# Two gate groups of the differential stage move behind the last row tile's scores

## The chip, the core and the metric

The kernel runs on one core of a Trainium2 chip. The core's engines are TensorE (PE, matrix products; its weight loads are listed as PEld), VectorE (DVE), ScalarE (ACT), GpSimd (POOL) and SyncE (SP, which issues the weight transfers). Each works through its own list of instructions in order and waits on semaphores that the others count up. The metric is the device time of one execution in microseconds, the median of the runs.

## The reference

One block of mixers and then two layers of a second block run over a sequence of 512 rows with 1024 columns. The change lies in one of the four branches of a layer of the second block, differential attention, and in the gates that stand beside it:

```python
def diff_branch(q, k, v, lq1, lk1, lq2, lk2, subln_g, lambda_init):
    ...
    def block(i, qb):
        qpos = (i * BLOCK_Q + jnp.arange(BLOCK_Q)).astype(F32)
        alibi = -slopes[:, None, None] * jnp.abs(qpos[:, None] - kpos[None, :])
        sc = jnp.einsum('bqchd,bkchd->bchqk', qb, k) + alibi[None, None]
        p = jax.nn.softmax(sc, axis=-1)
        a = p[:, 0] - lam * p[:, 1]
        return jnp.einsum('bhqk,bkhv->bqhv', a, v)

    o = sweep_query_blocks(block, q)
    o = rms_norm(o, subln_g) * (1.0 - lambda_init)
    return o.reshape(bsz, s, D_WIDTH).astype(dt)
...
def hybrid_layer(...):
    ...
    g = jax.nn.sigmoid(gl.astype(F32)).reshape(bsz, s, N_BRANCH, D_MODEL)
    merged = (g[:, :, 0] * (y_a @ w_up_a) + g[:, :, 1] * (y_b @ w_up_b)
              + g[:, :, 2] * (y_c @ w_up_c) + g[:, :, 3] * (y_d @ w_up_d))
```

So each of four heads has two softmaxes (components), and their weighted difference multiplies the values. Everything is float32.

## The kernel before

**Dense products.** Every projection is a block of weights, cut into units of two chunks of 128 rows and up to 512 columns. A unit is loaded by SP, ACT copies its high part (L1067, `wH`), DVE subtracts that to get the low part (L1616, `wL`), and PE then runs four groups on it, one for each of four 128-row or 128-column tiles t, each into its own accumulator bank 0 to 3. A group is six matmuls of 512 columns (three products of high and low parts, two chunks; L648 and L651). ACT starts the copy for the next unit when a group with t = 0 stands in its list, DVE the subtraction when one with t = 1 does.

**The differential stage.** It has 32 row tiles in two pairs. In each pair come eight tiles of the first component (tiles 0 to 7, then 16 to 23) and eight of the second (8 to 15, then 24 to 31). The three engines run the same loop over steps s, written out for each; PE's is

```python
for s in range(max(len(items) + 3, len(side))):
    if s < len(items): ...                      # scores of tile s: L776, L777
    if s < len(side) and side[s]:
        group(*side[s])                         # a gate group: L651
    if 2 <= s < len(items) + 2 and weighs(items[s - 2]): ...   # transposes of tile s-2: L796
    if 3 <= s < len(items) + 3 and weighs(items[s - 3]): ...   # product with the values, tile s-3: L807
```

`weighs` holds for the second component alone: a first component's tile has scores, a biased minimum and an exponential, and is then kept; it has no transposes and no product. On DVE a step first scales the product of tile s-4 (L1824, L1831, `ytok`), then adds the bias to tile s and takes its extreme (L1854), then, for the second component, combines tile s-1 with the kept one (L1863, L1864, L1866), in one step of four splits a query and a key into high and low parts (L1783, L1786), and last runs the subtraction L1616 if the step's gate group has t = 1. On ACT a step has the exponential (L1223), the emptying of tile s-2's transposes (L1232), the copy L1067 if the gate group has t = 0, a tanh that empties the gate bank if the group closes a block (L1166), in one step of four three rows for the next query and key (L1186, L1189, L1192), and a square (L1242).

What each waits for: scores wait for the bias of tile s-2 and, in one step of four, for DVE's split rows. Transposes wait for DVE's combination. A product waits for ACT's emptied transposes and for DVE's scaling of the product before it, since both use one bank.

**The gate groups beside it.** The stage's `side` list are the groups of the gate blocks G30 (less its first unit) and G31, 28 in all; the list `DIFF_IDLE` names the steps that get none.

**The drain.** Behind the loop PE transposes head 0 and head 1 of the result (L694) and goes on with block U30, whose first operand is those transposes. Head 0 must be scaled first: ACT loads the table of the square root and takes the roots in step 33 (L1534), behind its emptying of tile 31's transposes, DVE scales (L2503, L2504, L2509) in step 34, PE transposes, ACT empties (L1144), DVE subtracts (L1723).

Of the kernel before, what the change touches and what calls it, by code (L numbers as in the profile page):

```python
# [226 lines left out]
def diff_items():  # L227

    return [dict(kind="diff", h=h, t=t, comp=c, kmax=SEQ, head=h, q=((4 * c + h) // 2, h % 2),
                 k=((4 * c + h) // 2, h % 2), v=(h * P, P), y=h * P)  # L230
            for pair in (0, 2) for c in range(2) for h in (pair, pair + 1) for t in range(NT)]
# [30 lines left out]
def side_groups(gates, drain=None, done=0, idle=()):  # L262

    groups = [(b, i, t) for b in gates for i in range(len(b.units)) for t in range(NT)][NT * done:]
    if drain:
        groups += [(drain, 0, t) for t in range(NT)]
    steps = iter(groups)
    return [None if s in idle else next(steps) for s in range(len(groups) + len(idle))]


DIFF_IDLE = (1, 3, 17, 19)
Y_BANKS = (4, 5, 6, 7)
FOX_IDLE = (1, 5, 9, 13, 17, 21, 25, 29)

# [29 lines left out]
def build(nc, a, out):  # L304
# [8 lines left out]
    with ctx:  # L313
# [310 lines left out]
        def _(pe):  # L624
# [194 lines left out]
            def evacuated(b):  # L819

                for j in range(b.banks):
                    pe.wait_ge(free[j], b.nth[j] + 1)
# [132 lines left out]
            for l in range(DEPTH):  # L955
                L = l + 1

                def B(*names):
                    return [by_name[(L, name)] for name in names]
# [61 lines left out]
                evacuated(B("DV")[0])  # L1021
                softmax(diff_items(), v2, side_groups(B("G30", "G31"), done=1, idle=DIFF_IDLE))
                def head(h):
                    transposes(ytok, (h,), "y_ready", 0, each=1, banks=Y_BANKS)
# [17 lines left out]
        def _(act):  # L1042
# [92 lines left out]
            def hi_chunks(chunks, dst, scale, banks=None, columns=False):  # L1135

                for k in chunks if isinstance(chunks, tuple) else range(chunks):
                    i = n("tp") - 1
                    act.wait_ge(S["tp_done"], i + 1)
                    src = bank[banks[k] if banks else SC + i % TR_BANKS]  # L1140
                    if columns:
                        A(by_column(dst[:, k, :]), column_rows(src[:, :]), ACT.Copy).then_inc(S["tp_hi"], 1)
                    else:
                        A(dst[:, k, :], src[:, :], ACT.Copy, scale=scale(k)).then_inc(S["tp_hi"], 1)  # L1144
# [252 lines left out]
            for l in range(DEPTH):  # L1397
                L = l + 1

                def B(*names):  # L1400
                    return [by_name[(L, name)] for name in names]
# [134 lines left out]
                def drain(s):  # L1536
                    if s == 33:
                        head_roots(slice(0, 3))
                    elif s == 35:
                        hi_chunks((0,), yH, lambda k: g_sub[l], Y_BANKS)  # L1540
                softmax(diff_items(), side_groups(B("G30", "G31"), done=1, idle=DIFF_IDLE), q2, k2, drain)
                hi_chunks((1,), yH, lambda k: g_sub[l], Y_BANKS)
# [45 lines left out]
        def _(dve):  # L1588
# [124 lines left out]
            def lo_chunks(chunks, hi, lo, scale, banks=None, columns=False):  # L1713

                for k in chunks if isinstance(chunks, tuple) else range(chunks):
                    i = n("tp") - 1
                    dve.wait_ge(S["tp_hi"], n("tp_hi"))
                    src = bank[banks[k] if banks else SC + i % TR_BANKS]
                    if columns:
                        V.tensor_tensor(by_column(lo[:, k, :]), column_rows(src[:, :]),  # L1720
                                        by_column(hi[:, k, :].bitcast(F32)), ALU.subtract).then_inc(S["tp_free"], 1)
                        continue
                    V.scalar_tensor_tensor(out=lo[:, k, :], in0=src[:, :], scalar=scale(k),  # L1723
                                           in1=hi[:, k, :].bitcast(F32), op0=ALU.mult, op1=ALU.subtract).then_inc(
                        S["tp_free"], 1)
# [510 lines left out]
            for l in range(DEPTH):  # L2236
                L = l + 1

                def B(*names):
                    return [by_name[(L, name)] for name in names]  # L2240
# [265 lines left out]
                def scaled_head(h):  # L2506
                    z = ytok[:, :, h * P:(h + 1) * P]
                    r = by_head(st32b, slice(h, h + 1)).to_broadcast([P, NT, P])
                    V.tensor_tensor(z, z, r, ALU.mult).then_inc(S["y_ready"], 1)  # L2509

                def drain(s):
# [6 lines left out]
                    elif s == 35:  # L2518
                        scaled_head(2)
                softmax(l, diff_items(), side_groups(B("G30", "G31"), done=1, idle=DIFF_IDLE), q2, k2, drain)  # L2520
                lo_chunks((0,), yH, yL, lambda k: g_sub[l], Y_BANKS)
# [122 lines left out]
```

## Time and profile before

| | us |
|---|---|
| median of 3 runs (2563.37 to 2566.69) | 2566.26 |
| the profiled execution | 2568.43 |
| its span in the profile | 2566.3 |
| PE busy | 2532.4 (99%) |
| DVE busy | 1470.4 (57%) |
| ACT busy | 1095.9 (43%) |

A row of a timeline gives start, duration, engine, line, operation, output<-input and how many instructions are merged; in brackets stands how long the engine had been idle and what ended it. PE's matmuls overlap: a row of 0.39 us can be followed by the next after 0.23, so the distance between starts tells what an instruction costs. The two stages lie at 936 to 1016 us (layer 0) and 2047 to 2127 us (layer 1).

### The profile page before, as it was taken

The page shows a single profiled execution, that of the slowest core. Times are in us where ns is not written, and L with a number is a line of the kernel's source. Part 1 is how long each engine was busy: PE and PEld are TensorE (multiplying, and loading weights), DVE is VectorE, ACT ScalarE, POOL GpSimd, SP SyncE. Part 2 cuts the span into 40 slices and gives each one's busy share as a digit, 9 for nine tenths or more (in the row PEclk, how much of TensorE's full clock was granted, in tenths as well). Part 3 has the DMA queues.
Part 4 walks back from the last instruction along what each step waited for, and adds up shares of the span by engine and source line. Part 5 has one row for each costly group of instructions (what it writes and reads, how often), then busy time and mean ns, then how long its engine had stood idle before and what let it go on. Part 6 is the DMA issues. An engine that isn't in the chain of part 4 may idle for free.

```text
span 2566.3 us, 32954 instructions
## 1 busy us (share of the span) xinstructions
PE 2532.4 (99%) x12666; PEld 2106.0 (82%) x12666; DVE 1470.4 (57%) x2770; ACT 1095.9 (43%) x1927; POOL 44.5 (2%) x76
## 2 busy tenths in 40 slices
PE   8999999999999999999999999999999999999998
PEld 6888887788888888888888787888888887888887
DVE  6765768554546677644444586644447586544445
ACT  3436454333644657332222344335536483422223
POOL 0001000000000000000000000000000000000000
PEclk9998999999999999999999999999999999999999
DMA  4320222122313321233233232233122222333322
GB/s 147 90 67 21 75 83 87 54 82 92 98 58 89 87 89 50 73 116 99 92 97 99 75 99 66 66 99 115 42 93 69 97 72 81 92 99 99 97 93 89
DMA packets 118267, 217.53 MB, mean 85 GB/s; under 512 B 14176, under 2 KB 21648, under 8 KB 118112
## 3 DMA queue, kind: packets, MB, share of 16 engines
q1 hardware_dynamic: 114192, 201.60, 25.2%
q0 software_dynamic: 3776, 13.57, 2.0%
q8 instruction: 102, 1.67, 0.3%
q14 instruction: 53, 0.43, 0.1%
q10 hardware_dynamic: 144, 0.26, 0.0%
HBM read 211.20 MB, written 4.19 MB: 84 GB/s over the span
## 4 chain that ended last, share of the span: by engine, by line
PE 93%; DVE 4%; ACT 2%; issue 1%; DMA 0%; SPq 0%; ACTq 0%; DVEq 0%
PE bank L651 51%; PE bank L648 26%; PE bank L807 5%; PE bank L796 2%; PE bank L776 2%; PE bank L777 2%; PE bank L862 1%; PE bank L844 1%; DVE wL L1616 1%; PE bank L899 1%; PE bank L694 1%; ACT wH L1067 0%; PE bank L834 0%; DMA wraw<-in_w_in_dram 0%; PE bank L708 0%
## 5 line engine op out<-in xcount | busy, mean ns | idle before, releaser
L1616 DVE TENSOR_TENSOR wL<-wraw,wH 128x1024 fp32r<-128x1024 f32 (+1 forms) x388 | 460.2, 1186 | 654.8 <-ACT wH L1067 652.7
L1067 ACT ACTIVATE wH<-wraw 128x1024 fp32r<-128x1024 f32 (+1 forms) x388 | 398.4, 1027 | 893.0 <-PE bank L651 526.8
L651 PE MATMUL bank<-hH,wH 128*128 128x512 f32 x1704 | 686.0, 403 | 3.5 <-DVE wL L1616 2.3
L651 PE MATMUL bank<-hL,wH 128*128 128x512 f32 x1704 | 666.9, 391 | 0.0
L651 PE MATMUL bank<-hH,wL 128*128 128x512 f32 x1704 | 666.1, 391 | 0.0
L651 PEld LDWEIGHTS bank<-hH,wH 128*128 128x128 f32 x1704 | 321.1, 188 | 77.8 <-issue 8.9
L651 PEld LDWEIGHTS bank<-hL,wH 128*128 128x128 f32 x1704 | 321.0, 188 | 70.6 <-issue 7.7
L651 PEld LDWEIGHTS bank<-hH,wL 128*128 128x128 f32 x1704 | 320.6, 188 | 68.6
L648 PE MATMUL bank<-wH,hH 128*128 128x512 f32 (+2 forms) x736 | 283.7, 385 | 0.0
L648 PE MATMUL bank<-wH,hL 128*128 128x512 f32 (+2 forms) x736 | 278.1, 378 | 0.0
L648 PE MATMUL bank<-wL,hH 128*128 128x512 f32 (+2 forms) x736 | 278.0, 378 | 0.0
L807 PE MATMUL bank<-set,sbufPT 128*128 128x64 f32 (+1 forms) x1184 | 158.3, 271 | 4.4 <-DVE ytok L1831 2.3
L648 PEld LDWEIGHTS bank<-wH,hH 128*128 128x128 f32 x736 | 139.4, 189 | 26.7 <-DVE wL L1616 1.7
L648 PEld LDWEIGHTS bank<-wL,hH 128*128 128x128 f32 x736 | 139.0, 189 | 25.8
L648 PEld LDWEIGHTS bank<-wH,hL 128*128 128x128 f32 x736 | 139.3, 189 | 23.6
L807 PEld LDWEIGHTS bank<-set,sbufPT 128*128 128x128 f32 x1184 | 148.7, 193 | 9.5 <-issue 7.4
L648 PE MATMUL bank<-wH,yH 128*128 128x512 f32 x352 | 137.3, 390 | 1.0 <-DVE yL L2546 1.0
L648 PE MATMUL bank<-wL,yH 128*128 128x512 f32 x352 | 137.0, 389 | 0.0
L648 PE MATMUL bank<-wH,yL 128*128 128x512 f32 x352 | 137.0, 389 | 0.0
L1232 ACT ACTIVATE sbufPT<-bank 128x512 f32<-128x512 f32 (+2 forms) x192 | 94.5, 492 | 39.4 <-PE bank L796 38.5
L1824 DVE RECIPROCAL small<-small 128x1 f32<-128x1 f32 x192 | 31.1, 162 | 132.9 <-PE bank L807 131.2
L651 PE MATMUL bank<-yH,wH 128*128 128x512 f32 x256 | 100.4, 392 | 0.9 <-ACT yH L1144 0.5
(341 smaller groups left out, 3137.4 us busy)
## 6 DMA issues: line engine op xcount, KB each, us to landing
wraw<-in_w_in_dram SPq DMA_DIRECT2D x180, 512.0 KB, 3.5
wraw<-in_w_ffn_down_dram SPq DMA_DIRECT2D x44, 512.0 KB, 3.5
wraw<-in_w_ffn_gate_dram SPq DMA_DIRECT2D x40, 512.0 KB, 3.6
wraw<-in_w_ffn_up_dram SPq DMA_DIRECT2D x40, 512.0 KB, 3.6
wraw<-in_w_out_dram SPq DMA_DIRECT2D x24, 512.0 KB, 3.5
wraw<-in_w_up_a_dram SPq DMA_DIRECT2D x8, 512.0 KB, 3.5
wraw<-in_w_up_b_dram SPq DMA_DIRECT2D x8, 512.0 KB, 3.6
wraw<-in_w_up_c_dram SPq DMA_DIRECT2D x8, 512.0 KB, 3.5
```

The source lines that it names most:

```text
L648: mm = pe.matmul(bank[t][:, 0:b.cols], act_part[:, k, t * P:(t + 1) * P], w_part[:, kk, :], start=first, stop=last)
L651: mm = pe.matmul(bank[b.bank0 + t][:, :], w_part[:, kk, t * P:(t + 1) * P], act_part[:, k, :], start=first, stop=last)
L694: mm = pe.transpose(dst[:, t * P:(t + 1) * P], src[:, t, k * P:(k + 1) * P], ident[:, :])
L776: pe.matmul(dst[:, 0:kmax], q_split[slot][:, tok], k_twice[slot][:, keys], start=True, stop=False)
L777: mm = pe.matmul(dst[:, 0:kmax], q_split[slot][:, tok], k_low[slot][:, keys], start=False, stop=kind != "fox")
L796: mm = pe.transpose(bank[TP][:, c * P:(c + 1) * P], sbufS[:, y % 3, c * P:(c + 1) * P], ident[:, :])
L807: mm = pe.matmul(bank[PV][:, 0:w], sbufPT[:, y % 2, c * P:(c + 1) * P], (nat_values(it["t"], c) if kind == "nat" else v[:, c, :])[:, c0:c0 ...
L844: pe.matmul(bank[SC + pair % 2][:, :], k1[:, h, j * P:(j + 1) * P], q1[:, h, :], start=True, stop=True).then_inc(S["qk_done"], 1)
L1067: A(wH[:, u % W_SLOTS, 0:width], wraw[:, u % RAW_SLOTS, 0:width], ACT.Copy).then_inc(S["w_hi"], 1)
L1232: A(sbufPT[:, y % 2, 0:it["kmax"]], bank[TP][:, 0:it["kmax"]], ACT.Copy).then_inc(S["ptev"], 1)
L1616: V.tensor_tensor(wL[:, u % W_SLOTS, 0:width], wraw[:, u % RAW_SLOTS, 0:width], wH[:, u % W_SLOTS, 0:width].bitcast(F32), ALU.subtract).th ...
L1824: then(V.reciprocal(r, total))
```

## The change

```diff
-DIFF_IDLE = (1, 3, 17, 19)
+DIFF_IDLE = (1, 3, 5, 17, 19, 21)
```

The list is read by all three engines. Steps 5 and 21, both in a first component, lose their gate group; the 28 groups now end in step 33, not 31, so two of them stand behind the scores of tile 31. Groups that stood in steps 5 to 20 move one step back, those from step 21 on by two steps or, across steps with none, by more. The copy and the subtraction of each unit's weights move with them. Nothing is added or removed.

On PE, at the end of the stage in each layer. `sbufS` holds the combined tile, `sbufPT` its transposes, `hH`, `hL` and `wH`, `wL` the operands of a gate group. First before:

```order
L807 MATMUL bank<-set,sbufPT 128x128 x4
L796 MATMUL bank<-ident,sbufS 128x128 x4
L807 MATMUL bank<-set,sbufPT 128x128 x4
L796 MATMUL bank<-ident,sbufS 128x128 x4
L807 MATMUL bank<-set,sbufPT 128x128 x8
```

and now:

```order
L651 MATMUL bank<-hL,wH 128x512
L651 MATMUL bank<-hH,wL 128x512
L796 MATMUL bank<-ident,sbufS 128x128 x4
L807 MATMUL bank<-set,sbufPT 128x128 x4
L651 MATMUL bank<-hH,wH 128x512
L651 MATMUL bank<-hL,wH 128x512
L651 MATMUL bank<-hH,wL 128x512
L651 MATMUL bank<-hH,wH 128x512
L651 MATMUL bank<-hL,wH 128x512
L651 MATMUL bank<-hH,wL 128x512
L796 MATMUL bank<-ident,sbufS 128x128 x4
L807 MATMUL bank<-set,sbufPT 128x128 x8
```

Ahead of the transposes of tile 30 and of tile 31 there is now a gate group each.

On DVE, in the second pair of layer 0. Tile 24's combination is followed by tile 26's bias now, and the subtraction has moved ahead of the first scaling of the pair, two steps on:

```order
@@ -1158,5 +1158,4 @@
 L1864 SCALAR_TENSOR_TENSOR small<-small 128x1
 L1866 SCALAR_TENSOR_TENSOR sbufS<-sbufS,small,set1 128x512
-L1616 TENSOR_TENSOR wL<-wraw,wH 128x1024
 L1854 ISA sbufS,small<-bank4,tab 128x512
 L1854 ISA small 128x1
@@ -1171,4 +1170,5 @@
 L1864 SCALAR_TENSOR_TENSOR small<-small 128x1
 L1866 SCALAR_TENSOR_TENSOR sbufS<-sbufS,small,set1 128x512
+L1616 TENSOR_TENSOR wL<-wraw,wH 128x1024
 L1824 RECIPROCAL small<-small 128x1
 L1831 TENSOR_SCALAR ytok<-bank7,small 128x128
```

The last two rows are the scaling of tile 24, which frees the bank for tile 25's product.

On ACT, at the end of the stage, from the square in step 31 on. Before:

```order
L1242 ACTIVATE set,small<-ytok 128x128
L1232 ACTIVATE sbufPT<-bank 128x512
L1242 ACTIVATE set,small<-ytok 128x128
L1232 ACTIVATE sbufPT<-bank 128x512
L1242 ACTIVATE set,small<-ytok 128x128
L1534 ACT_TABLE_LOAD
```

and now:

```order
L1242 ACTIVATE set,small<-ytok 128x128
L1232 ACTIVATE sbufPT<-bank 128x512
L1166 ACTIVATE gbuf<-bank 128x512
L1242 ACTIVATE set,small<-ytok 128x128
L1232 ACTIVATE sbufPT<-bank 128x512
L1166 ACTIVATE gbuf<-bank 128x512
L1242 ACTIVATE set,small<-ytok 128x128
L1534 ACT_TABLE_LOAD
```

The last two gate banks are emptied behind the transposes of tile 30 and of tile 31, the second of them directly ahead of the square and the table load.

## Rows read from the trace of the kernel before

**Rows 1.** The page's part 4: the chain that ended last, shares by engine.
```profile
PE 93%; DVE 4%; ACT 2%; issue 1%; DMA 0%; SPq 0%; ACTq 0%; DVEq 0%
```

**Rows 2.** The same chain through the drain of layer 0: start, us, what.
```profile
1005.12 1.39 PE bank L651 x6
...
1011.19 1.28 ACT L1534
```

**Rows 3.** Timeline of the drain of layer 0, PE, ACT and DVE.
```profile
1006.34 0.60 PE L796 MATMUL bank<-ident,sbufS 128*128 128x128 f32 x4
...
1006.78 1.06 PE L807 MATMUL bank<-set,sbufPT 128*128 128x128 f32 x8
...
1007.47 0.59 ACT L1166 ACTIVATE gbuf<-bank 128x512 f32<-128x512 f32 x1
...
1007.95 0.31 ACT L1242 ACTIVATE set<-ytok 128x128 f32<-128x128 f32 x1
...
1009.59 0.66 PE L796 MATMUL bank<-ident,sbufS 128*128 128x128 f32 x4
1009.74 0.16 DVE L1824 RECIPROCAL small<-small 128x1 f32<-128x1 f32 x1 [0.20 <-PE bank L807]
...
1010.43 1.13 PE L807 MATMUL bank<-set,sbufPT 128*128 128x128 f32 x8 [0.18 <-DVE ytok L1831]
...
1013.95 1.26 PE L694 MATMUL bank<-ident,ytok 128*128 128x128 f32 x8 [0.52 <-DVE ytok L2509]
```

**Rows 4.** Timeline of DVE, layer 0: the bias of tile 6.
```profile
945.30 0.69 DVE L1854 CUSTOM_DVE_ANT_0 set<-bank,tab 128x512 f32<-128x512 f32 x1 [1.11 <-PE bank L777]
```

**Rows 5.** Timeline of PE: scores of tiles 19 and 28, tile 25's product, scores of tile 29.
```profile
978.02 0.47 PE L776 MATMUL bank<-yH 128*128 128x512 f32 x1
...
994.88 0.48 PE L776 MATMUL bank<-yL 128*128 128x512 f32 x1
...
997.25 1.06 PE L807 MATMUL bank<-set,sbufPT 128*128 128x128 f32 x8
998.07 0.48 PE L776 MATMUL bank<-yL 128*128 128x512 f32 x1
```

**Rows 6.** Timeline of ACT in the second pair of layer 0.
```profile
981.32 1.04 ACT L1067 ACTIVATE wH<-wraw 128x1024 fp32r<-128x1024 f32 x1
982.27 0.62 ACT L1186 ACTIVATE yH<-set 64x512 fp32r<-64x512 f32 x1
...
984.38 0.71 ACT L1223 ACTIVATE set<-set,small 128x512 f32<-128x512 f32 x1
...
989.14 0.63 ACT L1186 ACTIVATE yL<-set 64x512 fp32r<-64x512 f32 x1
...
991.08 0.72 ACT L1223 ACTIVATE sbufS<-sbufS,small 128x512 f32<-128x512 f32 x1
```

**Rows 7.** Timeline of DVE in the second pair of layer 0.
```profile
973.56 0.16 DVE L1824 RECIPROCAL small<-small 128x1 f32<-128x1 f32 x1 [0.27 <-PE bank L807]
...
982.39 1.23 DVE L1616 TENSOR_TENSOR wL<-wraw,wH 128x1024 fp32r<-128x1024 f32 x1 [0.52 <-ACT wH L1067]
983.54 0.68 DVE L1854 CUSTOM_DVE_ANT_0 set<-bank,tab 128x512 f32<-128x512 f32 x1
...
993.17 0.69 DVE L1783 TENSOR_TENSOR yL<-set,yL 64x512 fp32r<-64x512 f32 x1
...
994.60 0.69 DVE L1854 CUSTOM_DVE_ANT_0 sbufS<-bank,tab 128x512 f32<-128x512 f32 x1
...
996.33 0.16 DVE L1824 RECIPROCAL small<-small 128x1 f32<-128x1 f32 x1
```

**Rows 8.** Stretches: us, PE busy (x instructions), granted clock, DMA share, GB/s.
```profile
332.00:337.00 5.00, 2.04 (x15) 1.00 0.00 0
337.00:344.00 7.00, 6.46 (x24) 0.53 0.23 75
1009.00:1014.00 5.00, 3.56 (x28) 1.00 0.00 0
```

## The prediction, made before the result was known

> **What bounds the kernel now.** I began with the page's chain that ended last: 93% of the span is TensorE (PE) [rows 1], so the kernel ends earlier only if PE issues less or waits less. The change adds and removes no instruction. It can therefore win only the idle time of PE in the two differential stages, one a layer, and lose only by new idle time there. I then read the timeline of every engine through the stage of layer 0 (936 to 1016 us) and the same one in layer 1, 110.5 us later for the end of it and alike to a few hundredths. All times below are those of layer 0, and what they give counts twice.
>
> Two things are to be seen. First, up to the scores of row tile 31 PE issues almost without a pause; its waits lie in the drain behind them. From the transposes of tile 29 to those of tile 31 it takes 1009.59 - 1006.34 = 3.25 us [rows 3]. With nothing to wait for, the transposes of one tile take 0.44 us (1006.34 to 1006.78) [rows 3] and one tile's product with the values 0.82 (997.25 to 998.07) [rows 5], so two of each are 2.52, and 0.73 is waiting. Second, from tile 31's transposes on the chain leaves PE. ScalarE (ACT) empties them, squares, loads the table of the square root for 1.28 us, VectorE (DVE) scales [rows 2], and head 0's transposes stand at 1013.95, 4.36 us behind tile 31's [rows 3]. That second wait is a latency, which PE work in front of it doesn't cover; it is only moved.
>
> **What goes out.** A gate group is six matmuls, 1.39 us [rows 2]. One goes from step 5 and one from step 21, so PE could be 2.78 us earlier at the scores of tile 31.
>
> Step 5: DVE waited 1.11 us for the scores of step 6 [rows 4], so it has room for them to come a group earlier. I find no PE wait in the first pair. The subtraction for the next weights (L1616) now stands at step 16, ahead of tile 13's scaling, not at step 15. There DVE had waited only 0.27 us for PE [rows 7], and the subtraction holds it 1.15 (982.39 to 983.54) [rows 7]. Between 0 and 1.15 - 0.27 = 0.88 us of wait for PE could come of it. I take 0.25, near the low end, because the step ahead is shorter by the same subtraction.
>
> Step 21: here is the point on which my forecast rests. Before, the scores of tile 19 begin at 978.02 [rows 5]. Now they begin at 978.02 - 1.39 + 0.25 = 976.88. I carry ACT and DVE forward from there with the starts in the rows.
> - ACT reached the end of tile 20's exponential 3.30 us behind those scores (981.32) [rows 6]. Now 980.18.
> - The weight copy that stood there has moved to step 22, so the three rows of the next query and key and a square follow: 984.38 - 982.27 = 2.11 us [rows 6], then the exponentials of tiles 21 and 22 at 0.71 each (duration of the row at 984.38) [rows 6]: 983.71.
> - Then the weight copy, after whose start DVE's subtraction came 982.39 - 981.32 = 1.07 later [rows 6, 7], and the subtraction's 1.15 [rows 7]: tile 24's bias starts at 985.93.
> - Bias and exponential, about 0.7 each [rows 6, 7], then ACT's next three rows, 991.08 - 989.14 = 1.94 [rows 6]: tile 25's exponential starts at 989.27.
> - DVE's split rows came 2.09 us behind that start (991.08 to 993.17), tile 27's bias 1.43 behind them (994.60), the next instruction after tile 26's combination 1.73 behind that (996.33) [rows 6, 7]: 994.52.
> - Before, the instruction there was tile 24's scaling. Now it is L1616, 1.15 us, and the scaling starts at 995.67. Its product then frees PE 0.69 us later, as at 1009.74 to 1010.43 [rows 3]: 996.36.
>
> PE by itself would be at tile 25's product (997.25 - 978.02) - 1.39 = 17.84 us behind tile 19's scores [rows 5], at 994.72. So it loses 996.36 - 994.72 = 1.64 us on the way. Some 0.4 of it falls at step 28, where the scores wait for the rows that DVE has split by 992.79 and PE by itself would be at 976.88 + (994.88 - 978.02) - 1.39 = 992.35 [rows 5]; the rest, 1.2 us, is a wait of the product (L807) for `ytok`. Before, the scaling began at 996.33 [rows 7], which with the same 0.69 allows the product at 997.02, and it began at 997.25 [rows 5]: 0.23 us of room.
>
> Of the 2.78 us that the removals are worth, 0.25 + 1.64 = 1.89 are lost again. PE is 0.89 earlier at tile 31.
>
> **What comes in.** The two groups behind tile 31's scores. Unimpeded, from tile 29's transposes to tile 31's PE now takes 2.52 + 2 x 1.39 = 5.30 us, 2.05 more than the 3.25 before: the groups hide the 0.73 of waiting. Tile 31's transposes come 2.05 - 0.89 = 1.16 us later than before. Behind them stands the latency, and the change lengthens it: ACT now empties the last gate bank (a tanh, L1166) between emptying the transposes and loading the table. One such step holds ACT 0.48 us (1007.47 to 1007.95) [rows 3]. It runs under the exponential's table, since ACT goes on at once before and after it. Head 0's transposes come 1.16 + 0.48 = 1.64 us later. Everything behind them hangs on them as before; all of the delay reaches the end. The other moved steps (weight copies on ACT, one step later, later two) fall where ACT or DVE wait for PE anyway, except the one above. No DMA waits for a slot that matters: each weight is used over ten microseconds after its request. SyncE and GpSimd keep their order.
>
> **The sum**: two layers at 1.64 are 3.3 us. The profiled execution, 2568.43 us with a span of 2566.3, would become 2571.7; it lies 2.2 above the median of the runs, 2566.26, which becomes 2569.5. From no change, a measurement of this kernel can tell about 0.2%, 5.1 us. So the forecast is no difference that can be measured, with a small loss inside.
>
> **Rivals.**
> - *The removals pay in full.* DVE keeps up in the second pair, say because ACT's three rows run before the weight copy and DVE gets ahead. Then tile 31's transposes come -2.78 + 2.05 = -0.73, head 0's -0.25: the kernel gains 0.5 us, 2565.8. For it speaks that DVE is busy only part of the stage; against it the 0.23 us of room above. If also the tanh hid, it would be 1.5 us, 2564.8, still no measurable gain. Chance 0.13.
> - *The clock falls in the drain.* Slower by a measurable amount. The two waits left, for tile 31's product and for head 0's transposes, now stand close together with little work between them: in the 5 us in front of head 0's transposes I count tile 31's transposes and two products, 0.44 + 2 x 0.82 = 2.1 us of work. Before, PE was busy 3.56 of 5 us (1009 to 1014) and the granted clock stayed 1.00; at 332 to 337, with 2.04 of 5, it then stood at a mean of 0.53 for 7 us, that is at the lower of its two levels, 1.2 GHz instead of 2.4, for most of them [rows 8]. Such a fall costs 7.0 x 0.47 = 3.3 us. One of the two stages falling gives 2569.5 + 3.3 = 2572.8, both 2576.1. It decides from the point where a drain no longer passes as the two of before did; between 3.56 and 2.04 us of work no row tells where that is. Against it: the longest single wait would be about 1.7 us, head 0's transposes at 4.84 behind tile 31's less the last product, which begins some 2.3 behind them and takes 0.82. Chance 0.2. The Trainium skill, TensorE: Matmul & The Clock Gate, section HAM oscillation, says that gaps between bursts of matmuls throttle the engine again, so that each next burst starts cold. By that rule the new gaps cost the 3.3 us named; the trace agrees at 337 and doesn't at 1009, where the gaps were smaller.
> - *The groups are not where the diff says.* `side_groups` could run out of steps. The order of PE shows 12 matmuls behind tile 31's scores in each layer, so this falls away.
>
> **How the numbers follow.** Forecast 0.62, its own range 2567.5 to 2571.4 (0.6 to 2.6 us a layer: the wait at step 16 between 0 and 0.88, the hand-offs between engines a tenth or two each over ten of them). Removals in full 0.13. Clock 0.2. Anything else 0.05. The range 2565.0 to 2574.0 takes in the second case and one fallen stage of the third. Slower by over 0.2% (above 2571.4): the third case and the edge of the first, 0.21. Faster (under 2561.1): 0.03, since all waits of both drains together, 2 x (0.73 + 4.36 - 0.44 - 2 x 0.82) = 6.0 us, would have to go. Within: 0.76.
>
> **What would show it.** In the profile after: PE waits on L807 for `ytok` around 994 to 997 and 2104 to 2107, about 1 us each, where there are none now; L1616 directly in front of that scaling on DVE; no wait of PE between tile 29's and tile 31's transposes; head 0's transposes some 4.8 us behind tile 31's, not 4.36; the granted clock 1.00 through both drains. The forecast is wrong if the stage's end comes at or before 1013.95 and 2124.4 in the profile (second case), or the clock reads under 1 there (third).

## The result, and the profile after

| | before | after |
|---|---|---|
| median of the runs, us | 2563.53 (22 runs) | 2568.26 (22 runs) |
| lowest and highest | 2561.2, 2569.49 | 2565.07, 2572.47 |
| ratio to before, 95% interval | | 1.0017 (1.0011 to 1.0023) |
| profiled execution, its span | 2568.43, 2566.3 | 2571.06, 2568.9 |
| PE busy | 2532.4 (99%) | 2532.9 (99%) |

The change costs 4.4 us by the ratio (2.8 to 5.9): a small loss, just within the 5.1 us that the text ahead calls no difference, with the end of its interval beyond. A second measurement of both kernels gave 1.0020 (1.0011 to 1.0029).

The busy times of the profile's page say nothing on where it comes from. What says it is the timeline of each of the two stages, counted from the first matmul of tile 0's scores. All times in the tables below are counted so, in us, and "stage" is the distance to the first matmul of block U30 (L651 with `yH`). The two layers agree within 0.05.

| | before | after | moved |
|---|---|---|---|
| scores of tile 24 | 49.48 | 47.08 | -2.40 |
| scores of tile 28 | 58.50 | 56.61 | -1.89 |
| scores of tile 31 | 68.04 | 67.29 | -0.75 |
| transposes of tile 31 | 73.21 | 74.65 | +1.44 |
| transposes of head 0 | 77.57 | 79.43 | +1.86 |
| stage | 79.09 | 80.96 | +1.87 |

So PE enters the second component of the second pair 2.4 us early, has 0.75 of it left at its end, and gives back more than that in the drain. Three places carry most of this. The first is tile 25's product. PE's timeline of the changed kernel, layer 0 (start, duration, engine, line, operation, tiles; in brackets the idle time and what ended it):

```profile
992.26 0.39 PE L651 MATMUL bank<-hH,wL 128*128 128x512 f32 x1
992.63 0.63 PE L796 MATMUL bank<-ident,sbufS 128*128 128x128 f32 x4
994.01 1.13 PE L807 MATMUL bank<-set,sbufPT 128*128 128x128 f32 x8 [0.75 <-DVE ytok L1831]
```

and DVE's at the same time:

```profile
991.52 0.75 DVE L1866 SCALAR_TENSOR_TENSOR sbufS<-sbufS,small,set 128x512 f32<-128x512 f32 x1
992.19 1.22 DVE L1616 TENSOR_TENSOR wL<-wraw,wH 128x1024 fp32r<-128x1024 f32 x1
993.33 0.15 DVE L1824 RECIPROCAL small<-small 128x1 f32<-128x1 f32 x1
993.52 0.35 DVE L1831 TENSOR_SCALAR ytok<-bank,small 128x128 f32<-128x128 f32 x1
```

DVE doesn't idle anywhere in this. It runs the weight subtraction for 1.14 us, and only then the scaling that frees the bank. Where [rows 5] had the product directly behind its transposes, it now waits 0.75 us.

The second place is the drain, with PE's rows to be held against [rows 3]:

```profile
1003.18 0.60 PE L796 MATMUL bank<-ident,sbufS 128*128 128x128 f32 x4
1003.61 1.06 PE L807 MATMUL bank<-set,sbufPT 128*128 128x128 f32 x8
1004.43 0.47 PE L651 MATMUL bank<-hH,wH 128*128 128x512 f32 x1
...
1005.89 0.60 PE L796 MATMUL bank<-ident,sbufS 128*128 128x128 f32 x4
1006.32 1.06 PE L807 MATMUL bank<-set,sbufPT 128*128 128x128 f32 x8
...
1008.61 0.60 PE L796 MATMUL bank<-ident,sbufS 128*128 128x128 f32 x4
1009.04 1.06 PE L807 MATMUL bank<-set,sbufPT 128*128 128x128 f32 x8
1010.84 1.13 PE L807 MATMUL bank<-set,sbufPT 128*128 128x128 f32 x8 [0.73 <-DVE ytok L1831]
1013.39 1.26 PE L694 MATMUL bank<-ident,ytok 128*128 128x128 f32 x8 [1.43 <-DVE ytok L2509]
1014.92 0.47 PE L651 MATMUL bank<-yH,wH 128*128 128x512 f32 x1 [0.27 <-ACT yH L1144]
```

From tile 29's transposes to tile 31's it is 1008.61 - 1003.18 = 5.43 us with no wait in between. Each group there takes 1.46 to 1.48 (the first from 1004.43 to 1005.89, six matmuls behind a product), not 1.39. Head 0's transposes follow tile 31's by 4.78. ACT shows why that is more than the 4.36 of before:

```profile
1009.25 0.60 ACT L1232 ACTIVATE sbufPT<-bank 128x512 f32<-128x512 f32 x1 [1.35 <-PE bank L796]
1009.74 0.59 ACT L1166 ACTIVATE gbuf<-bank 128x512 f32<-128x512 f32 x1
1010.22 0.31 ACT L1242 ACTIVATE set<-ytok 128x128 f32<-128x128 f32 x1
1010.42 0.20 ACT L1242 ACTIVATION_READ_ACCUMULATOR set<-ytok 128x1 f32 x1
1010.64 1.28 ACT L1534 ACT_TABLE_LOAD   x1
1011.93 0.21 ACT L1534 ACTIVATE small<-small 128x12 f32<-128x12 f32 x1
```

The tanh holds ACT from 1009.74 to 1010.22, ahead of the square and of the table of the square root.

The third place is behind the drain. The windows of PE (from and to, PE's busy time, the granted clock, DMA) through layer 0's drain and through layer 1's:

```profile
1007.00:1018.00 11.00, 8.57 (x45) 0.88 0.09 34
...
2120.00:2131.00 11.00, 8.48 (x52) 1.00 0.13 46
```

In layer 0 the clock fell to its lower level, 1.2 GHz, once block U30 had begun; in the same stretch of layer 1 it stayed at 1.00. The matmuls there last 0.63 us, each next one starting 0.43 later, where those at the full clock start 0.23 apart:

```profile
1015.22 0.57 PE L651 MATMUL bank<-yH,wL 128*128 128x512 f32 x1
1015.71 0.80 PE L651 MATMUL bank<-yL,wH 128*128 128x512 f32 x1
1016.31 0.63 PE L651 MATMUL bank<-yH,wH 128*128 128x512 f32 x1
1016.73 0.63 PE L651 MATMUL bank<-yH,wL 128*128 128x512 f32 x1
```

What that costs is read from stage to stage. Tile 0's scores begin at

```profile
933.96 0.39 PE L776 MATMUL bank<-yH 128*128 128x512 f32 x1
...
2047.59 0.39 PE L776 MATMUL bank<-yH 128*128 128x512 f32 x1
```

so 1113.63 us apart, against 2046.86 - 936.38 = 1110.48 before. The stage explains 1.87 of the 3.15, and I put the other 1.3 down to the fall. From 2047.59 to the end of the span it is 521.31 us against 519.44, which is 1.87 again: layer 1 had no fall. The first stage began 2.42 us sooner than before, since the clock fell elsewhere and for less time in code that the change doesn't touch (the granted clock at 180 to 200, 240 to 260 and 340 to 360 us was 0.77, 0.83 and 0.89 before, and 0.73, 1.00 and 1.00 after). The spans add up: 1.87 + 1.87 + 1.3 - 2.4 = 2.6.

### The profile page after: what moved, and what is told of

Read it like the earlier page. It is cut to its first block, busy times and chain, and to the rows that moved or that the text cites. A ratio compares the mean times of both kernels' runs of the same rounds, so it can differ in the third digit from the quotient of the medians.

```text
span 2568.9 us, 32954 instructions
## 1 busy us (share of the span) xinstructions
PE 2532.9 (99%) x12666; PEld 2104.5 (82%) x12666; DVE 1470.5 (57%) x2770; ACT 1096.1 (43%) x1927; POOL 45.2 (2%) x76
## 4 chain that ended last, share of the span: by engine, by line
PE 91%; DVE 5%; ACT 2%; issue 1%; DMA 0%; SPq 0%; DVEq 0%; ACTq 0%
PE bank L651 50%; PE bank L648 26%; PE bank L807 4%; PE bank L796 2%; PE bank L776 2%; PE bank L777 1%; PE bank L862 1%; PE bank L844 1%; DVE wL L1616 1%; PE bank L899 1%; PE bank L694 1%; ACT wH L1067 0%; DVE hL L1723 0%; PE bank L834 0%; DMA wraw<-in_w_in_dram 0%
## 5 line engine op out<-in xcount | busy, mean ns | idle before, releaser
L651 PE MATMUL bank<-hH,wH 128*128 128x512 f32 x1704 | 686.1, 403 | 3.3 <-DVE wL L1616 2.2
L651 PE MATMUL bank<-hL,wH 128*128 128x512 f32 x1704 | 666.6, 391 | 0.0
L651 PE MATMUL bank<-hH,wL 128*128 128x512 f32 x1704 | 666.0, 391 | 0.0
L651 PEld LDWEIGHTS bank<-hH,wH 128*128 128x128 f32 x1704 | 320.9, 188 | 77.7 <-issue 8.9
L651 PEld LDWEIGHTS bank<-hL,wH 128*128 128x128 f32 x1704 | 320.8, 188 | 70.7 <-issue 7.7
L651 PEld LDWEIGHTS bank<-hH,wL 128*128 128x128 f32 x1704 | 320.4, 188 | 68.2
L651 PE MATMUL bank<-yH,wH 128*128 128x512 f32 x256 | 100.8, 394 | 0.9 <-ACT yH L1144 0.5
```

The costliest lines, as they stand in the source:

```text
L651: mm = pe.matmul(bank[b.bank0 + t][:, :], w_part[:, kk, t * P:(t + 1) * P], act_part[:, k, :], start=first, stop=last)
```

## The experiments

Two questions: which of the moved groups costs what, and what holds the end of the stage. Each edit is against the kernel named. The stage lengths decide, since they repeat within about 0.1 us where the clock doesn't fall, while the times of whole executions spread over 5 us and more. The kernels with the short subtraction, the short tanh, bank 5 alone and early roots alone were executed once, with the profile; their whole times are not used.

**One removal at a time** (against before).

```diff
-DIFF_IDLE = (1, 3, 17, 19)
+DIFF_IDLE = (1, 3, 5, 17, 19)     # step 5 alone
+DIFF_IDLE = (1, 3, 17, 19, 21)    # step 21 alone
```

> Only step 5 goes without a gate group; the groups end in step 32. The measure is the stage's length, from the first matmul of tile 0's scores to the first of U30: 79.09 us before (layer 0), 80.96 after the change. Theory A (the removal at step 21 meets a full queue of DVE in the second pair, the one at step 5 does not): PE is about 1 us earlier at the scores of tile 31, the last group comes in the drain and hides part of its waits; the stage takes 78.7 +- 0.3, the kernel is 0 to 1.5 us faster than before. Rival B (every removed group is given back by the drain, wherever it was, because the chain through the square root's table sets the end): half of the change's 1.87, 80.0. Rival C (the granted clock in the drain alone makes the difference): 79.1 wherever the clock reads 1.00.

> Only step 21 goes without a gate group; the groups end in step 32. Theory A: the scores of tile 24 wait about 0.9 us for the split rows, DVE's subtractions come late in steps 22 to 27, nothing of the 1.39 us is won at tile 31 (its scores come 0.3 later), the last group in the drain adds 0.6; the stage takes 80.0 +- 0.3 and the kernel is about 1.8 us slower. Rival B: 80.0 too, but with PE about 1.4 us earlier at tile 31's scores. Rival C: 79.1.

| | tile 24 | tile 28 | tile 31 | T31 | head 0 | stage | ratio (95%) |
|---|---|---|---|---|---|---|---|
| step 5 alone | 48.29 | 57.37 | 67.46 | 73.50 | 77.83 | 79.35 | 1.0000 (0.9991 to 1.0009) |
| step 21 alone | 49.22 | 58.71 | 68.80 | 74.84 | 79.17 | 80.70 | 1.0015 (1.0006 to 1.0024) |

(T31: transposes of tile 31.) Step 5 alone missed my 78.7 by 0.65, and the gain of up to 1.5 us that I had put on it (ratio 1.0000); it is 0.26 longer than before, so the 80.0 of the second theory missed as well, and the 79.1 of the third is 0.2 off, more than stages repeat to. It brings tile 24's scores 1.19 us forward, of which 0.58 is left at tile 31. I had let the gain run through the second pair undiminished, but there a wait stands that neither the kernel before nor the changed one had, for ACT's emptied transposes of the tile before:

```profile
989.15 0.63 PE L796 MATMUL bank<-ident,sbufS 128*128 128x128 f32 x4 [0.35 <-ACT sbufPT L1232]
```

Step 21 alone came out as the theory said in kind, but 0.7 longer than its 80.0: removing a group makes tile 31's scores *later* by 0.76, where I had expected 0.3. The second theory had them 1.4 us earlier. Tile 24's scores wait for the split rows,

```profile
980.38 0.47 PE L776 MATMUL bank<-yH 128*128 128x512 f32 x1 [0.95 <-DVE yH L1786]
```

and two waits of 0.23 and 0.36 for ACT follow. Where DVE and ACT set the pace, a group taken from PE is no time gained. In the drain the group that comes in adds 0.85 us (80.70 - 68.80 = 11.90 from tile 31's scores to the end, against 79.09 - 68.04 = 11.05 before); the rest of its 1.39 hides waits.

**The subtraction behind the scaling** (against after: in step 27 DVE's subtraction is put off until behind step 28's scaling).

```diff
+LATE = 27
...
+                    if kind == "diff" and s == LATE + 1:
+                        split(side[LATE][0].first_unit + side[LATE][1] + LOOK)
...
-                    if s < len(side) and side[s] and side[s][2] == 1:
+                    if s < len(side) and side[s] and side[s][2] == 1 and not (kind == "diff" and s == LATE):
```

> The changed kernel, with DVE's low-part subtraction of step 27 run in step 28 behind the scaling of tile 24, not ahead of it. Theory A: PE's wait of 0.75 us for that scaling goes, and nothing else takes its place; the stage takes 80.96 - 1.0 = 79.9 to 80.2, the kernel is about 1.8 us faster than the changed one and 2.2 slower than before (ratio to before 1.001). If the subtraction is not the cause (DVE as a whole is late), the wait stays at over 0.5 us and the stage at 80.9.

The stage is 80.11 in both layers, the wait of 0.75 is gone, and tile 31's scores stand at 66.44 instead of 67.29; the ratio is 1.0010 (1.0001 to 1.0019). The order of those two instructions on DVE is worth 0.85 us a layer.

**A shorter subtraction** (against after; in steps 23 and 27 only 256 of 1024 columns are subtracted, the other 768 are left out).

```diff
-                    width = kn * b.cols
+                    width = cut or kn * b.cols
...
-                        split(b.first_unit + u + LOOK)
+                        split(b.first_unit + u + LOOK, 256 if kind == "diff" and s in (23, 27) else None)
```

> The changed kernel, but DVE's subtraction L1616 in steps 23 and 27 takes 256 of its 1024 columns; the low parts of the other 768 columns of those two weight units are left out (PE reads what lies there). Stage before 79.1, after 80.95 us. Theory A (the second pair loses because DVE's subtractions come where it has no room): the waits for split rows at steps 24 and 28 and the one of 0.75 us for tile 25's product go, the scores of tile 31 stand 1.3 to 1.8 us sooner than in the changed kernel (65.5 to 66.0 behind tile 0's, not 67.3), stage 79.2 to 79.6. Rival B (PE or ACT sets the pace in the second pair): the scores of tile 31 at 67.1 to 67.3, stage 80.8 to 81.0.

Tile 31's scores at 65.75, 1.54 sooner than after; the waits at tile 28's scores and tile 25's product are gone, and head 0's transposes stand at 77.91, 1.52 sooner. One part missed: tile 24's scores stay at 47.08. They can't move by this edit. In the changed kernel DVE splits the rows for them behind a wait of 0.66 us for ACT's rows, and the subtraction of step 23 comes only after that:

```profile
979.51 0.69 DVE L1783 TENSOR_TENSOR yH<-set,yH 64x512 fp32r<-64x512 f32 x1 [0.66 <-ACT yH L1192]
980.21 0.69 DVE L1786 TENSOR_TENSOR yH<-set,yH 64x512 fp32r<-64x512 f32 x1
...
982.30 1.23 DVE L1616 TENSOR_TENSOR wL<-wraw,wH 128x1024 fp32r<-128x1024 f32 x1 [0.80 <-ACT wH L1067]
```

The stage is 79.79 and 79.45. In both layers the clock fell behind the drain, in layer 0 early enough to lengthen the stage itself. So the subtractions of steps 23 and 27 account for 1.5 of the 2.0 us that PE loses on its way to tile 31.

**The tanh in the chain** (against after; the last gate bank's tanh takes 32 of 512 columns, the others are left out).

```diff
-                        A(gbuf[:, t, half * SEQ:(half + 1) * SEQ], bank[t][:, :], ACT.Tanh, scale=0.5).then_inc(
+                        width = 32 if b.name == "G31" and t == 3 else SEQ
+                        A(gbuf[:, t, half * SEQ:half * SEQ + width], bank[t][:, 0:width], ACT.Tanh, scale=0.5).then_inc(
```

> The changed kernel, but the last tanh of the gate bank that ACT empties behind emptying tile 31's transposes takes 32 columns, not 512; the other 480 columns of that bank's tanh are left out. Stage length is counted from the first matmul of tile 0's scores to the first of block U30 (before 79.1, after 80.95 us). Theory A (that tanh stands in the chain from tile 31's transposes over the square root's table to head 0's): head 0's transposes come 0.36 us sooner behind tile 31's (4.42 instead of 4.78), stage 80.5 to 80.65. Rival B (the tanh is hidden, the 0.42 more between tile 31's and head 0's transposes is DVE's or the product's): the distance stays 4.7 to 4.8 and the stage 80.9 to 81.0. Time of one look: A 0.7 us under the changed kernel, which one look can't show; the stage decides.

The stages are 80.51 and 80.55, 0.45 and 0.40 shorter. Head 0's transposes stand 4.39 behind tile 31's in both layers, not 4.78, and the wait ahead of them falls from 1.43 to 1.03. The tanh is in the chain, with 0.39 us.

**Tile 30's product in a bank of its own** (against after).

```diff
+                        dst = bank[PV]
+                        if kind == "diff" and s == len(items) + 1:
+                            dst = bank[SC + 1]
...
-                            pe.wait_ge(S["y_done"], y)
+                            pe.wait_ge(S["y_done"], y - 1 if kind == "diff" and s > len(items) else y)
...
-                        src = bank[PV][:, 0:w]
+                        src = bank[SC + 1 if kind == "diff" and s == len(items) + 2 else PV][:, 0:w]
```

> The changed kernel, but tile 30's product goes into bank 5, free by then, so tile 31's product no longer waits 0.73 us for the scaling of tile 30's. Nothing is left out. Theory A (head 0's transposes wait for the chain tile 31's transposes, emptying, tanh, table load, root, scaling, not for PE's products): tile 31's product starts 0.73 us sooner and the wait ahead of head 0's transposes grows from 1.43 to about 2.15; stage unchanged, 80.9 to 81.0. Rival B (the product's chain sets head 0's transposes): the stage is 0.5 to 0.7 shorter, 80.2 to 80.5.

PE's timeline in layer 0:

```profile
1004.22 0.60 PE L796 MATMUL bank<-ident,sbufS 128*128 128x128 f32 x4
1004.65 2.01 PE L810 MATMUL bank<-set,sbufPT 128*128 128x128 f32 x16
1009.00 1.26 PE L694 MATMUL bank<-ident,ytok 128*128 128x128 f32 x8 [2.34 <-DVE ytok L2512]
```

The wait of 0.73 is gone, the next grew from 1.43 to 2.34, and head 0's transposes stand where they stood, 4.78 behind tile 31's. The stage is 80.94 in layer 0; in layer 1 it is 81.40, with head 0's transposes at the same 79.42, because the clock fell behind them (the first matmuls of U30 take 0.76 and 0.63 us there). PE's products aren't what the end waits for.

**Filler in the drain** (against after: 4 matmuls of 512 columns between the last two products, 7 ahead of head 0's transposes, into a free bank; their result is not used).

```diff
+            def filler(count):
+                for _ in range(count):
+                    pe.matmul(bank[SC + 1][:, :], hH[:, 0, 0:P], hH[:, 0, :], start=True, stop=True)
```

> The changed kernel with eleven more matmuls of 512 columns into a bank that nothing reads, four ahead of tile 31's product and seven ahead of head 0's transposes, where PE waits: the granted clock is taken away as a cause. Theory A plus the clock: the stage stays at 80.9 to 81.1 in both layers, the clock reads 1.00 through both drains and behind them, and the kernel is 0.3 to 1.5 us faster than the changed one in the median, less than the 4 us that it lost. Rival C (the clock is the whole loss): the time goes back to that before. If the clock falls only now and then, the profile of one execution may show nothing, the median should.

The stages are 80.86 and 80.97, the ratio is 1.0015 (1.0006 to 1.0023), and the clock falls behind neither drain. With PE's waits filled the stage is as long as without, so its length owes nothing to the clock. The filler doesn't show that the clock is no part of the loss of the whole kernel: the interval of its ratio holds the changed kernel's 1.0017 as well as the 1.0014 that two stages of 1.87 make.

**How often the clock falls.** Thirteen profiles, 26 drains, sorted by the wait ahead of head 0's transposes ("a fall" means matmuls at 1.2 GHz's pace in the first 25 us of U30):

| kernels | waits of PE (us) ahead of tile 31's product, then of head 0's transposes | drains | with a fall |
|---|---|---|---|
| before, step 5 alone, step 21 alone, early roots (below, 3 profiles) | at most 0.73, then at most 0.52 | 12 | 0 |
| filler | filled | 2 | 0 |
| after (2 profiles), scaling first, short tanh, short subtraction, bank 5 | 0.73, then 1.03 to 1.43, or 2.34 alone | 12 | 5 |

The five: layer 0 in both profiles of the changed kernel, both layers with the short subtraction, layer 1 with bank 5. The changed kernel's second profile comes from this run:

> The changed kernel once more, beside the kernel with early roots on one chip, for the clock in a further pair of drains and for the size of the loss. Theory A (twice 1.86 us of stage and, in some executions, a fall of the clock behind a drain at about 1.3 us each, seen in 4 of the 12 profiled drains of this length without filler): 3.7 plus about 0.9, so 4.6 us over before, ratio 1.0018. Rival B (the falls are no part of it): 3.7 us, ratio 1.0014. The intervals will touch; the profile's clock in its two drains is the part that can speak.

It gave 1.0020 (1.0011 to 1.0029), stages 81.41 and 80.95, and these two windows:

```profile
1007.00:1020.00 13.00, 11.56 (x44) 0.74 0.12 42
2118.00:2131.00 13.00, 10.48 (x60) 1.00 0.13 42
```

(The "4 of the 12" in its expectation counted step 21 alone among the long drains; sorted by the wait, it belongs to the short ones.) Between the two stages' starts lie 1114.36 us here, 2.0 more than the 1.87 of the stage explains. Worked out in this way the five falls cost 1.3, 0.6, 1.1, 0.5 and 2.0 us, 1.1 on average. At 5 of 12 and two drains that is some 0.9 us an execution. With 3.7 from the stages it makes 4.6, and the two measurements say 4.4 and 5.1. The intervals of the whole-kernel ratios can't separate 3.7 from 4.6. That the falls come with the longer wait is supported by the count, not proven: if they came equally often in both groups of twelve, all five would stand in this one in some 2% of cases, and the line between the groups was drawn after the profiles. Their mean share rests on five of them.

**Taking the latency out, in the kernel before.** If the end of the stage hangs on ACT's table load behind tile 31's transposes, then that load can go ahead: in step 33 head 0 to 2's squares are all there. DVE's means move to step 32, the roots ahead of ACT's emptying in step 33.

```diff
+                    if kind == "diff" and s == 33:
+                        extra(s)
...
-                    if extra:
+                    if extra and not (kind == "diff" and s == 33):
...
-                    if s == 33:
+                    if s == 32:
```

> The kernel before with only the means in step 32 and the roots, with their table load, ahead of the emptying of tile 31's transposes; tile 30's product stays in its bank. Nothing is left out. With both edits the stage was 78.0 us, against 79.1. Theory A (the table load in the chain is the larger part): stage 78.4 to 78.7. Rival B (the gain of 1.1 is the freed product's, the table load only a condition of it): 78.9 to 79.1. Between: the two add.

and with bank 5 for tile 30's product added:

> The kernel before (no group moved), with the latency of the drain shortened: DVE's means at the end of step 32, ACT's table load and roots at the start of step 33, ahead of emptying tile 31's transposes, and tile 30's product into bank 5, so that tile 31's doesn't wait for its scaling. Nothing is left out. Theory A (the end of the stage is a latency chain through ACT's table load): stage 78.1 to 78.5 us instead of 79.1, so 1.2 to 2 us a kernel, ratio 0.9992 to 0.9995 against before and about 0.998 against the changed kernel. Rival B (the products and DVE's scaling of the heads set it, the table load is hidden): stage 78.9 to 79.2, ratio 1.0000.

> The same kernel as with early roots and bank 5 (before's order of groups), timed again, now beside the changed kernel on one chip. The stages say 2 x 1.1 = 2.2 us under before, ratio 0.9991. Theory A (the stage's gain reaches the end in full): ratio 0.9988 to 0.9994, and both measurements together exclude 1. Rival B (it is given back behind the stage): ratio 1.0000.

| | T31 | head 0 | stage | ratio to before (95%) |
|---|---|---|---|---|
| before | 73.21 | 77.57 | 79.09 | |
| early roots | 73.21 | 76.90 | 78.42, 78.46 | not timed |
| early roots, bank 5 | 73.24 | 76.50 | 78.03, 78.00 | 0.9995 (0.9986 to 1.0004) |
| the same again | 73.23 | 76.49 | 78.01, 78.04 | 0.9991 (0.9982 to 1.0000) |

ACT's rows with both edits, layer 0, where [rows 2] had the load at the end:

```profile
1003.79 1.28 ACT L1539 ACT_TABLE_LOAD   x1
...
1005.08 0.21 ACT L1539 ACTIVATE small<-small 128x12 f32<-128x12 f32 x1
1005.20 0.58 ACT L1237 ACTIVATE sbufPT<-bank 128x512 f32<-128x512 f32 x1
...
1007.35 1.26 PE L694 MATMUL bank<-ident,ytok 128*128 128x128 f32 x8 [0.36 <-DVE ytok L2514]
```

The early roots give 0.67 a layer, bank 5 another 0.4, where in the changed kernel bank 5 alone gave nothing. I take it that the table load stood in front of it there; bank 5 without early roots was not run on the kernel before. Together it is 2.2 us a kernel by the stages, and both layers pass it on: from stage to stage it is 1109.40 us, 1.08 under before, and from layer 1's stage to the end of the span 518.35, 1.09 under. As whole-kernel times it is 2560.65 (11 runs) against 2562.78 (15), and 2561.59 (11) against 2562.95 (21). That is the best of the versions run, 0.2 to 0.3% under the changed kernel; against before neither interval excludes 1, so the gain is shown by the stages, and the times only lean towards it.

## Why the prediction was right, and where its steps were off

The direction and the mechanism came as forecast, and the median with them: 2568.26 against 2569.5, a small loss inside what is called no difference. That the two medians lie so close is in part luck. The three runs of the kernel before that the forecast started from had a median of 2566.26, 2.7 us above the 2563.53 of 22 runs, and the loss was larger than the forecast 3.3 us, by about one; the two errors have opposite signs. By its steps, per layer:

| step | forecast | measured |
|---|---|---|
| the two removals | -2.78 | -2.71 |
| subtraction ahead of tile 13's scaling, step 16 | +0.25 | +0.14 |
| second pair, to tile 31's scores | +1.64 | +1.82 |
| tile 29's to tile 31's transposes | +2.05 | +2.18 |
| tile 31's to head 0's transposes | +0.48 | +0.42 |
| sum | +1.64 | +1.85 |
| clock, per drain | 0 | about +0.45 on average |

- *The removals.* The next scores behind the two removed groups stand 1.36 and 1.35 earlier.
- *Step 16.* PE waits 0.17 us at 970.76 for `ytok`, near the low end of 0 to 0.88, as taken; in all, the scores lose 0.14 between the two removals.
- *The second pair.* The wait for tile 25's product came at the place and to the instruction named: 0.75 of idle time, and 1.14 in PE's starts between tiles 28's and 31's scores (from -1.89 to -0.75), against 1.2 forecast. At tile 28's scores 0.42 is lost, as forecast (0.4). A further 0.26 is lost ahead of that, 0.17 of it at tile 24's scores, which I had left out: DVE's split rows end at 980.90, the scores begin at 981.04. The scaling-first and short-subtraction kernels show the cause of the larger part by acting on it: 0.85 and 1.54 come back.
- *The drain.* The term was 0.13 too small, since a group behind a product takes 1.46 to 1.48, not the 1.39 of one behind scores [rows 2]. That the groups would hide the 0.73 us of waiting between tile 29's and tile 31's transposes held: PE has no wait there.
- *The latency.* It moved and grew by the tanh, as put, by 0.42 instead of 0.48: the short tanh takes 0.39 of it back.
- *First rival, removals in full.* It falls. It needed DVE to keep up in the second pair; the two kernels with one removal each show even one group's room eaten up: step 5's 1.19 shrinks to 0.58, and step 21's turns into 0.76 of delay.
- *Second rival, the clock.* I gave it 0.2 as a fall at 3.3 us a stage, and put the clock at nothing in the sum. It is neither: it falls in 5 of 12 such drains and costs 1.1 on average. The sign I named, "the clock reads 1.00 through both drains", held for the drains and was aimed at the wrong stretch: the fall came behind them. The working had a slip too. I held 2.1 us of work in 5, a sum of distances between starts, against 3.56 of 5, which is busy time of rows. Like for like the windows say 2.84 of 5 in both layers of after:

```profile
1008.40:1013.40 5.00, 2.84 (x23) 1.00 0.00 0
2122.00:2127.00 5.00, 2.85 (x22) 1.00 0.00 0
```

  The rule cited ahead, of bursts that start cold behind a gap (the Trainium skill, TensorE: Matmul & The Clock Gate, section HAM oscillation), agrees with the rows in layer 0 and not in layer 1, whose gaps are the same to 0.02 us. That section tells it of waits for data that are longer than the gaps here, a condition that the prediction left out. Gap lengths alone don't decide a fall in these rows; what does was not settled.
- *Third rival.* It fell away beforehand, and the timeline has the twelve matmuls in the drain.

What the loss has over the forecast's 3.3 us is thus 0.4 of sizes and, by the count above, some 0.9 of clock.

## What to carry to other kernels

Before taking filler work from an early step, carry the other engines forward from there. PE has no time to win where it doesn't idle, and if another engine has only 0.2 us of room behind it, most of a group taken out can come back as waits. Look at which instruction a moved helper lands in front of; here two neighbours on VectorE, in the other order, were worth 0.85 us a layer. In a drain that ends in a latency chain, shorten the chain (load the table while the last tiles still run); work put in front of it only moves it.

## What the runs showed of the hardware that I had not expected

- The same drain, to 0.02 us, is followed by a fall of PE's clock in one layer and not in the other of one execution. A fall behind a drain costs 0.5 to 2.0 us.
- Falls of this kind in early stages, in code that no kernel here changes, make up much of the spread between executions: the first differential stage began anywhere from 928.74 to 936.38 us in the 13 profiles (the granted clock from 180 to 200 us was 0.91 in the first of these two and 0.77 in the second, from 240 to 260 it was 1.00 and 0.83), while what is measured from its start repeated within about 0.1 us.
- A group of six 512-column matmuls costs 1.46 to 1.48 us behind 128-column products (1.39 behind scores, [rows 2]): its second matmul starts 0.31 behind its first (1004.43 to 1004.74) instead of 0.23. Why it does was not looked into.
